# Four gate chunks of the modulation: weighted and added over the rows by VectorE instead of TensorE

## The edit

For the chunks 4, 5, 10 and 11, VectorE multiplies each of the eight row blocks of the chunk by the float32 conditioning of its partition and adds them up in the float32 tile `acc`. It then splits `acc` into two bfloat16 parts, and TensorE sums these over the partitions with two matmuls of ones. The splitting and the two matmuls are recorded before the last convolution piece of the following step (for chunk 11 at the end of the stage). `cbm` and the eight copies that filled it are gone.

```diff
-            cbm = B("cbm", [8, 128], BF16, oU + 8 * KB)
+            ones = B("ones", [128], BF16, oU + 6912)
+            ahl = [B(f"ahl{i}", [512], BF16, oU + (8 + i) * KB) for i in range(2)]
+            acc = B("acc", [512], F32, oU + 10 * KB)
...
-                    MM([(p_[:, :], cbm.t[:, kc, :], wt[:, kc, :], kc == 0, kc == 7) for kc in range(8)], [wk] + cbm.k(), pk)
...
+            def ada_weighted(ci):
+
+                wt, wk = use("ada", ci)
+                ck = ["cact", wk]
+                Vsmul(acc.t[:, :], wt[:, 0, :], cact[:, 0:1], ck, acc.k())
+                for kc in range(1, 8):
+                    Vstt(acc.t[:, :], wt[:, kc, :], cact[:, kc:kc + 1], acc.t[:, :], ALU.mult, ALU.add, ck + acc.k(), acc.k())
+
+            def ada_summed(ci):
+                hi, lo = [b.t[:, :] for b in ahl]
+                Vcopy(hi, acc.t[:, :], acc.k(), ahl[0].k())
+                Vtt(lo, acc.t[:, :], hi, ALU.subtract, acc.k() + ahl[0].k(), ahl[1].k())
+                p_, pk, _ = bank()
+                rd = ones.k() + ahl[0].k() + ahl[1].k()
+                MM([(p_[:, :], ones.t[:, :], h, h is hi, h is lo) for h in (hi, lo)], rd, pk)
+                ada_add(ci, p_, pk)
...
-            def ada_piece(ci):
+            def ada_first(ci):
                 def f():
                     if ci == 4:
-                        for kc in range(8):
-                            Vsmul(cbm.t[:, kc, :], cact[:, kc:kc + 1].to_broadcast([128, 128]), 1.0, ["cact"], cbm.k((kc * 128, 128)))
+                        P.op("pool", lambda e: e.memset(ones.t[:, :], 1.0), [], ones.k())
...
-                    ada(ci)
+                    if ci in FM:
+                        ada(ci)
+                        if ci == 9:
+                            mod_finish(2)
+                    else:
+                        ada_weighted(ci)
                     done_w()
-                    if ci == 9:
-                        mod_finish(2)
-                return (1.9, f)
+                return (0.01, f)
+
+            def ada_last(ci):
+                def f():
+                    ada_summed(ci)
+                return (0.5, f)
...
             for m in range(8):
-                cps += [conv_piece(m, T) for T in main] + [ada_piece(4 + m)]
+                cps += [conv_piece(m, T) for T in main]
+                cps = cps[:len(cps) - 1] + ([ada_last(3 + m)] if m and 3 + m not in FM else []) + cps[len(cps) - 1:] + [ada_first(4 + m)]
+            cps.append(ada_last(11))
             weave(gla_pieces(main[-1]), cps[0:2 * NT])
             run(cps[2 * NT:])
```

More of the change, by code:

```diff
@@ L622, in record, with ada_add @@
             WG = ["wg6"] + [("wg6", r) for r in (0, 16, 32, 64, 80, 96)]
[L624 to L631, removed]
+            FM = {0: 0, 1: 0, 2: 1, 3: 1, 6: 2, 7: 2, 8: 3, 9: 3}
+            def ada_add(ci, p_, pk):
+                if ci in FM:
+                    j0 = FM[ci] * 8 + (ci % 2) * 4
                     Vtt(modT[:, j0:j0 + 4], p_[:, 0:4], cst[:, C_BADA + j0:C_BADA + j0 + 4], ALU.add,
@@ L636, in ada @@
                     o = (ci % 2) * 512
-                    MM([(p_[:, :], cbm.t[:, kc, :], wt[:, kc, :], kc == 0, kc == 7) for kc in range(8)], [wk] + cbm.k(), pk)
                     Vtt(b_.t[:, o:o + 512], p_[:, :], b_.t[:, o:o + 512], ALU.add, pk + b_.k((o, 512)), b_.k((o, 512)))
+            def ada(ci):
+                wt, wk = use("ada", ci)
+                p_, pk, _ = bank()
+                MM([(p_[:, jj:jj + 1], wt[:, kc, jj * 128:(jj + 1) * 128], cact_bf[:, kc:kc + 1], kc == 0, kc == 7)
+                    for jj in range(4) for kc in range(8)], [wk, "cactbf"], pk + [("free", wk[1])])
+                ada_add(ci, p_, pk)
+            def ada_weighted(ci):
+                wt, wk = use("ada", ci)
+                ck = ["cact", wk]
[6 more added lines that the diff above has]
+                Vtt(lo, acc.t[:, :], hi, ALU.subtract, acc.k() + ahl[0].k(), ahl[1].k())
+                p_, pk, _ = bank()
+                rd = ones.k() + ahl[0].k() + ahl[1].k()
+                MM([(p_[:, :], ones.t[:, :], h, h is hi, h is lo) for h in (hi, lo)], rd, pk)
+                ada_add(ci, p_, pk)
             def mod_finish(which):
@@ L1311, in f @@
                                  gb[b].k(), dma=f"c{2 + b}")
-                    ada(ci)
-                    done_w()
-                    if ci == 9:
-                        mod_finish(2)
-                return (1.9, f)
+                    if ci in FM:
+                        ada(ci)
[3 more added lines that the diff above has]
+                        ada_weighted(ci)
+                    done_w()
+                return (0.01, f)
[3 more added lines that the diff above has]
+                return (0.5, f)
             cps = []
             for m in range(8):
-                cps += [conv_piece(m, T) for T in main] + [ada_piece(4 + m)]
+                cps += [conv_piece(m, T) for T in main]
+                cps = cps[:len(cps) - 1] + ([ada_last(3 + m)] if m and 3 + m not in FM else []) + cps[len(cps) - 1:] + [ada_first(4 + m)]
+            cps.append(ada_last(11))
             weave(gla_pieces(main[-1]), cps[0:2 * NT])
```

## What the kernel has to compute

```python
c_act = jax.nn.silu(c)                                # (B, D), D = 1024
mod = c_act @ w_ada[l] + b_ada[l]                     # (B, 6D)
shift1, scale1, gate1, shift2, scale2, gate2 = jnp.split(mod, 6, axis=-1)
h = modulate(rmsnorm(x, norm1_w[l]), shift1, scale1)
...                                                   # GLA branch, short-convolution branch, merge to z
x = x + gate1[:, None, :] * (z @ w_out[l])
h2 = modulate(rmsnorm(x, norm2_w[l]), shift2, scale2)
m = jnp.square(jax.nn.relu(h2 @ w_mlp1[l])) @ w_mlp2[l]
x = x + gate2[:, None, :] * m
```

## Baseline

| | us |
|---|---|
| Time, median of 3 runs (lowest to highest) | 1265.73 (1265.2 to 1265.75) |
| Span of the profiled execution, slowest core (core 4) | 1265.2 |
| Spans of the even cores, 17 subtiles | 1260.4 to 1265.2 |
| Spans of the odd cores, 15 subtiles | 1242.4 to 1245.4 |
| TensorE busy on core 4 | 1224.7 (97%) |
| VectorE busy | 720.2 (57%) |
| ScalarE busy | 436.7 (35%) |

### Its profile

How to read it: one execution, slowest core, us unless ns; L and a number is a source line. 1 busy time by engine, 2 the same in 40 slices (tenths; PEclk the granted TensorE clock), 3 DMA queues, 4 the chain that set the end, 5 groups by cost and what they waited for, 6 DMA issues and landing times.

```text
span 1265.2 us, 20102 instructions; the slowest of 8 cores (1242.4 to 1265.2 us)
## 1 busy us (share of the span) xinstructions
PE 1224.7 (97%) x7094; PEld 657.9 (52%) x7094; DVE 720.2 (57%) x1206; ACT 436.7 (35%) x988; POOL 96.6 (8%) x150
## 2 busy tenths in 40 slices
PE   3899999999999999999999999999999999999996
PEld 2665665455555555555555545555445545544553
DVE  3467866666666543333332476766655656653776
ACT  5577876431111332111111255421112121123453
POOL 3004433200000000000000000000000000000000
PEclk9899999999999999999999999999999999999999
DMA  8930001535336312111222900032230330033222
GB/s 227 244 103 26 26 2 37 114 62 106 67 66 111 75 34 34 34 34 34 41 40 57 312 1 1 6 79 41 33 62 1 68 65 2 1 67 68 84 101 102
DMA packets 16168, 84.41 MB, mean 67 GB/s; under 512 B 2128, under 2 KB 2224, under 8 KB 10432
## 3 DMA queue, kind: packets, MB, share of 16 engines
q0 software_dynamic: 8784, 58.76, 23.4%
q1 hardware_dynamic: 7136, 24.03, 5.1%
q10 hardware_dynamic: 144, 0.26, 0.1%
HBM read 124.40 MB, written 8.91 MB: 105 GB/s over the span
## 4 chain that ended last, share of the span: by engine, by line
PE 91%; DMA 4%; DVE 1%; ACT 1%; issue 1%; POOL 1%; POOLq 0%; DVEq 0%; ACTq 0%
PE psf L494 90%; DMA wsl_a<-w_ada 3%; PE psf L504 2%; DMA wsl_a<-w_conv 1%; DVE Bt_a L487 1%; ACT Bt_a L439 0%; ACT hT_a L480 0%; DVE x_a L461 0%; DVE S_a L461 0%; POOL xb_a L577 0%; DVE tmp_a L446 0%; POOL wsl_a L540 0%; POOL S_bf_a L455 0%; ACT on_a L439 0%; ACT h32T_a L439 0%
## 5 line engine op out<-in xcount | busy, mean ns | idle before, releaser
L494 PE MATMUL psf<-hT_a,wsl_a 128*128 128x384 bf16 (+1 forms) x3488 | 665.7, 348 | 3.0 <-DMA wsl_a<-w_conv 1.3
L494 PEld LDWEIGHTS psf<-hT_a,wsl_a 128*128 128x128 bf16 x3488 | 340.5, 98 | 299.3 <-issue 7.4
L439 ACT ACTIVATE tmp_a<-psf 128x512 f32<-128x512 f32 (+1 forms) x280 | 149.0, 533 | 530.9 <-PE psf L494 519.7
L494 PE MATMUL psf<-wsl_a,aT_a 128*128 128x512 bf16 (+1 forms) x1096 | 238.1, 377 | 0.0
L494 PEld LDWEIGHTS psf<-wsl_a,aT_a 128*128 128x128 bf16 x1096 | 107.2, 98 | 126.2 <-issue 0.2
L446 DVE TENSOR_TENSOR tmp_a<-tmp_a,psf 128x384 f32<-128x384 f32 (+1 forms) x80 | 48.6, 608 | 158.6 <-ACT tmp_a L439 158.6
L446 DVE TENSOR_TENSOR aT_a<-tmp_a 128x384 bf16<-128x384 f32 (+1 forms) x128 | 78.6, 616 | 96.1 <-ACT tmp_a L439 93.7
L446 DVE TENSOR_TENSOR x_a<-x_a,tmp_a 128x512 f32<-128x512 f32 x171 | 117.6, 689 | 18.6 <-DVE tmp_a L446 4.0
L446 DVE TENSOR_TENSOR tmp_a<-psf,g2b_a 128x512 f32<-128x512 f32 (+1 forms) x137 | 94.0, 686 | 59.2 <-PE psf L494 58.3
L455 POOL TENSOR_SCALAR S_bf_a<-S_a,dec 128x256 bf16<-128x256 f32 x64 | 59.1, 941 | 124.6 <-DVE S_a L461 124.6
L494 PE MATMUL psf<-ogT_a,wsl_a 128*128 128x384 bf16 (+1 forms) x320 | 65.4, 347 | 0.0
(11 more groups left out here) (163 smaller groups left out, 895.7 us busy)
## 6 DMA issues: line engine op xcount, KB each, us to landing
wsl_a<-w POOLq DMA_DIRECT2D x16, 1024.0 KB, 9.6
wsl_a<-w_ada POOLq DMA_DIRECT2D x12, 1024.0 KB, 12.6
x_a<-x_cur SPq DMA_DIRECT2D x17, 512.0 KB, 6.3
wsl_a<-w_merge POOLq DMA_DIRECT2D x8, 1024.0 KB, 8.9
out<-x_a SPq DMA_DIRECT2D x15, 512.0 KB, 2.7
wsl_a<-w_conv POOLq DMA_DIRECT2D x8, 768.0 KB, 8.1
xb_a<-x_cur SPq DMA_DIRECT2D x9, 512.0 KB, 4.7
xb_a<-x_cur POOLq DMA_DIRECT2D x8, 512.0 KB, 19.8
```

What stands on the lines that cost most here:

```text
L439: P.op("act", lambda e: e.activation(out=out, in_=in_, func=func, **kw), r, w, cost=0.19 + 0.00083 * size(in_) + (0.2 if "accum_out" in kw ...
L494: ins = e.matmul(out=o, lhsT=l, rhs=rh, start=st, stop=sp_)
```

## Measured

About level: a run takes 0.48% less time than it did.

The changed kernel takes 1260.84 us (median of 6 runs) against 1265.99 us for the kernel before (median of 6): 5.15 us less, a ratio of the medians of 0.9959. The ratio on record, 0.9952 with a 95% interval of 0.994 to 0.9964 (4.6 to 7.6 us less), leaves out one run of the six (1328.85 us), in which the clock was lower on one die. The forecast was 1261.2 us.

The account below looks back on a forecast made before the run. The prediction took TensorE to bound the kernel where the change acts. 24 fewer matmuls save 5.2 us, less about 0.7 us for stalls and the reordered schedule, with VectorE's work fitting: 1261.2 us, range 1258.5 to 1267.0.

Parts of the forecast that it names:

- TensorE bounds the stage, so what leaves it comes off the end: Convolution stage, at 320 and 360 us: TensorE busy 40.00 of 40 us, so instructions removed there shorten the kernel if VectorE keeps up.
- 24 matmuls at 0.218 us, 5.2 us: Gate chunks on TensorE: 32 matmuls of 512 columns removed, 8 added, net 24 priced by pitch, 5.2 us saved.
- 6.9 us of VectorE per chunk: Added VectorE work per gate chunk: one scaling, seven multiply-adds, a copy and a subtraction, 6.9 us; 27.7 us in all.
- It fits into VectorE's free time: One convolution step takes TensorE about 22 us and leaves VectorE some 8 us free, so 6.9 us fit, barely.
- ten scalings of the convolution moved from VectorE to ScalarE: Convolution: some copies and scalings can go over to ScalarE, busy 7 of 40 us; no time gain was stated.
- 0.7 us taken off for stalls and the new order: First two steps, where VectorE also serves the last recurrence tile, and the reordered schedule: about 0.7 us of gain lost.
- The way to the other side, VectorE holding TensorE up for some 2 us at each chunk: Multiply-adds delay convolution or recurrence work: 8 us lost over four chunks against 5.2 gained, 1268.5 us; chance of slower 0.15.
- The later release of the weight slots: Weight loads of the gate chunks: the slot comes free some us later, but its next load has a whole step of slack.

## Looking back

### Why the prediction was right

The main cause: TensorE runs without idle time through the convolution stage, and the change takes 24 of its 512-column matmuls away (32 with the broadcast matrix, 8 with ones). The stage became 5.0 us shorter on a core on which the clock fell once in both kernels (294.0 to 289.0 us), 5.1 us where it did not fall (292.5 to 287.4 us), the kernel 5.15 us. With the 24 matmuls put back and everything else left as after the change, the kernel took 1266.65 us against 1266.88 before, ratio 1.0 (0.9991 to 1.0009). That settles it: the count of matmuls is the gain, and the order of the work is not. The forecast took off 4.5 us net, 5.2 less 0.7 us for stalls, so its gain was 0.6 us too small; that the time came as near as 0.4 us is in part luck, since the median of the kernel before moved from 1265.73 to 1265.99 us with more runs.

- **TensorE bounds the stage, so what leaves it comes off the end.** Right. TensorE is busy for 39.8 to 40 of 40 us in every stretch from 240 to 440 us, before and after, at a granted clock of 1.00, the 2.4 GHz level; on the core compared (6) its waits from 230 to 480 us stayed one of 1.5 us. The two stretches that the forecast read, from 320 to 400 us, hold the matmuls of only one of the four chunks (394 us); the other three (257, 279 and 418 us) lie in stretches that were as full. Behind the stage the time is unchanged: 779.9 us from the first merge weight load to the end before, 779.8 after.
- **24 matmuls at 0.218 us, 5.2 us.** Right. 5.0 us over 24 are 0.208 us each; the marks are given to 0.1 us, so that is 0.20 to 0.22. Taking the pitch (busy time over count) was needed, since the mean record of 379 ns overlaps with its neighbours and would have given 24 x 0.379 = 9.1 us. The Trainium skill, page "VectorE: DVE Perf Modes", section "The TRN2 errata — SBUF-src ops pay a fixed extra latency per instruction", gives 215 ns for a matmul of 512 columns; the trace agrees, with 0.20 to 0.22 us.
- **6.9 us of VectorE per chunk.** Right: 0.48 + 7 x 0.748 + 0.42 + 0.68 = 6.8 us. The Trainium skill gives, in the same section, (N + 151)/0.96 ns for a float32 addition, 691 ns at 512 columns; the subtraction here, with a bfloat16 operand and result, took 684 ns, 1% less.
- **It fits into VectorE's free time.** Right, and with more room than "barely". Without the 28 multiply-adds the stage took 288.7 us, with them 289.0, with twice as many 288.9, the last at 37.2 of 40 us of VectorE. Two things are seen to make the room. The multiply-adds need nothing from TensorE and fill VectorE's gaps in the convolution: those of one chunk stand within some 10 us, out of some 23 us that a convolution step takes, and done twice within some 25 us. And ten scalings of the convolution moved from VectorE to ScalarE (30 to 20 on VectorE, 10 to 20 on ScalarE), as the forecast had thought possible. From 190 to 480 us VectorE's busy time rose by only 17.2 us (177.1 to 194.3) for 27 us of new work, and ScalarE's by 7.6 us (89.5 to 97.1); the eight broadcast copies left as well.
- **0.7 us taken off for stalls and the new order.** This term was mis-sized. On the core compared no new wait of TensorE appeared, and the stage without VectorE's multiply-adds took 288.6 to 289.4 us on three cores, against 288.7 to 289.0 us with them, so stalls by VectorE's new work do not show. Without the deduction the forecast would have been 1260.5 us.
- **The way to the other side, VectorE holding TensorE up for some 2 us at each chunk.** It did not happen, even with the work doubled.

The later release of the weight slots, which the forecast called harmless, is in the trace too: the queue that loads the weights waits 32.8 us in total for the weighing, in three waits, and on that core (6) TensorE waits for no weight load between 230 and 480 us. On core 4 it waits once for a convolution weight, 1.3 us before and 1.1 us after.

### What to carry to other kernels

Where one engine is busy all through a stage, count the instructions that leave it and price them by their pitch in an unbroken run, not by the length of a record. Work given to another engine can be free where it does not need the saturated one and fits into the other's gaps: here VectorE took it even when done twice, 37 of 40 us busy, with no delay of the stage. To see a gain of 0.4%, measure between two marks around the stage, on cores on which the clock fell equally often; a mean clock in two digits does not tell them apart (0.99 from 190 to 480 us on cores 4 and 6 before the change, 296.0 and 294.0 us between the marks).

### What the runs showed of the hardware that was not expected

Cores that run the same program in the same execution differ by 3.5 us where their clocks differ, two thirds of what this change brings. Of the kernel before, core 0 (first fence) and core 4 (second) from 190 to 240 us:

```profile
190.00:215.00 25.00, 22.32 (x158) 13.70 (x159) 18.39 (x37) 16.96 (x47) 9.16 (x11) 1.00 0.13 43
215.00:240.00 25.00, 22.54 (x149) 13.00 (x151) 14.69 (x34) 13.24 (x44) 11.30 (x15) 1.00 0.74 148
```

```profile
190.00:215.00 25.00, 22.43 (x149) 13.41 (x148) 16.60 (x32) 17.12 (x48) 7.24 (x8) 0.93 0.13 43
215.00:240.00 25.00, 22.71 (x149) 12.87 (x147) 14.27 (x36) 13.35 (x43) 13.28 (x17) 0.93 0.74 148
```

TensorE has gaps here on both cores (22.3 to 22.7 of 25 us busy). Core 4 was granted 0.93 of the clock, part of the time at the lower level of 1.2 GHz; core 0 stayed at 1.00. In stretches of 5 us the clock of core 4 is below 1.00 at 205 to 210 us and again at 230 to 240 us. From the last modulated input to the first merge weight load core 0 took 480.5 - 188.0 = 292.5 us and core 4 485.3 - 189.3 = 296.0 us; cores 2 and 6, with one fall, took 293.7 and 294.0 us. From 240 to 480 us the clock was 1.00 on all four. What decides on which core the clock falls was not tried.

The issue of the last store by ScalarE's queue took 0.41 us on all four cores with 17 subtiles, before and after the change, but 1.85 to 2.27 us on all four in the kernel with the weighing done twice, which has 32 more instructions for VectorE and the same stores; the cores with 15 subtiles took 0.37 to 0.41 us in all three. The cause stays open.
